# Expert weights in transfers of 2 MB with rows of 16 KB, in place of 1 MB with rows of 8 KB

## The diff under test

Two neighbouring slots are filled by one transfer of 2 MB, for which both sides are contiguous over 16 KB in a partition. Slots 0-1 take the first half of gate, 2-3 that of up, 4-5 and 6-7 the second halves, 8-9 and 10-11 the halves of down. To make down's rows contiguous, a partition takes two neighbouring rows of down, and the transpose of the hidden activations reads every second column (`mid[:, c::2]`). A pair of slots is freed once for both halves: gate and up after 32 matmuls in place of 16, down after 16 in place of 8. TensorE waits for 2 MB of gate and 2 MB of up before the first matmul on them. Expert 0 is loaded in 2 MB transfers; expert 1's gate and up come in halves of 1 MB, each behind its own signal, and its down in 2 MB. The last expert's down stays in column blocks.

```diff
-        wd_v = wd.rearrange("e (f p) n -> e f p n", p=P)
+        wd_v = wd.rearrange("e (f p c) n -> e f p (c n)", p=P, c=2)
...
+        LOADS = [("gate", 0, 0), ("up", 0, 2), ("gate", 1, 4), ("up", 1, 6), ("down", 0, 8), ("down", 1, 10)]
...
+        def last_use(kind, s):
+
+            return s // 4 * 4 + 3 if kind != "down" else s + 1
...
             def expert_chunks(n, e, ends=False):
...
+                for kind, a, s in LOADS:
+                    if ends and kind == "down":
+                        for c in (2 * a, 2 * a + 1):
+                            sp.wait_ge(freed[last_use(kind, s)], n)
+                            sp.dma_start(ring[:, 8 + c, :].rearrange("p (f n) -> p f n", f=4),
+                                         wd_end[e, :, :, c * 512:(c + 1) * 512]).then_inc(arrived[8 + c], 16)
+                        continue
+                    w_v = {"gate": wg_v, "up": wu_v, "down": wd_v}[kind]
+                    src = w_v[ds(e, 1), a, :, :].rearrange("o p n -> (o p) n")
+                    if in_halves(n) and kind != "down":
+                        for half in range(2):
+                            sp.wait_ge(freed[4 * a + 2 + half], n)
+                            sp.dma_start(ring[:, s + half, :], src[:, half * 2048:(half + 1) * 2048]
+                                         ).then_inc(arrived[s + half], 16)
+                        continue
...
+                        sp.wait_ge(freed[last_use(kind, s)], n)
+                    sp.dma_start(ring[:, s:s + 2, :].rearrange("p a n -> p (a n)"), src).then_inc(arrived[s], 16)
...
+                    for m in range(4):
+                        g, half = m // 2, m % 2
+                        s = 4 * g + half
+                        if in_halves(n) and half == 1:
+                            landed(s, 0)
+                            landed(s + 2, 0)
+                        else:
+                            landed(4 * g, n)
+                            landed(4 * g + 2, n)
...
+                                    xgT[:, 4 * m + c, q, :],
+                                    ring[:, s:s + 3:2, c * FF + hh * 256:c * FF + (hh + 1) * 256],
+                                    start=(m == 0 and c == 0), stop=(m == 3 and c == 3))
+                        if half == 1 or n_is_first(n):
+                            mm.then_inc(freed[s + 2], 1)
...
-                        mm = nc.tensor.transpose(ps_mid[:, c * P:(c + 1) * P], mid[:, c * P:(c + 1) * P], ident[:, :])
+                        src = mid[:, c * P:(c + 1) * P] if ends and q == QUAD - 1 else mid[:, c::2]
+                        mm = nc.tensor.transpose(ps_mid[:, c * P:(c + 1) * P], src, ident[:, :])
...
-                        s = chunk_landed(8 + f, n)
+                        s = 8 + f
+                        landed(8 + f // 2 * 2, n)
...
-                        mm.then_inc(freed[s], 1)
+                        if f % 2 == 1:
+                            mm.then_inc(freed[s], 1)
```

More of the change, by code:

```diff
@@ L262, in build, with chunk_used, in_halves @@
         wu_v = wu.rearrange("e (g p c) n -> e g p (c n)", g=2, c=8)
-        wd_v = wd.rearrange("e (f p) n -> e f p n", p=P)
[L267 to L274, removed]
+        wd_v = wd.rearrange("e (f p c) n -> e f p (c n)", p=P, c=2)
+        LOADS = [("gate", 0, 0), ("up", 0, 2), ("gate", 1, 4), ("up", 1, 6), ("down", 0, 8), ("down", 1, 10)]
         def landed_before(s):
             return W_CHUNKS // RAW if s < RAW else 0
-        def chunk_used(eng, j, items):
+        def chunk_used(eng, s, items):
             if not (isinstance(items, int) and items <= 0):
-                eng.wait_ge(freed[slot_of(j)], items)
-        def signal_of(j):
-            return slot_of(j + 1 if CHUNKS[j][0] == "gate" else j)
+                eng.wait_ge(freed[s], items)
+        def last_use(kind, s):
+            return s // 4 * 4 + 3 if kind != "down" else s + 1
+        def in_halves(n):
+            return isinstance(n, int) and n == 1
         def n_is_first(n):
@@ L350, in expert_chunks @@
             def expert_chunks(n, e, ends=False):
-                for j, (kind, a, c0) in enumerate(CHUNKS):
-                    s = slot_of(j)
+                for kind, a, s in LOADS:
[13 more added lines that the diff above has]
+                        continue
                     if n_is_first(n) and s < RAW:
-                        sp.wait_ge(w_lo, W_CHUNKS - RAW + s + 1)
+                        sp.wait_ge(w_lo, W_CHUNKS - RAW + s + 2)
                     elif n_is_first(n):
@@ L1157, in gather, with landed @@
                     mm.then_inc(x_ps, 1)
-            def chunk_landed(j, n):
-                s = slot_of(j)
+            def landed(s, n):
                 pe.wait_ge(arrived[s], 16 * (landed_before(s) + n) + 16)
-                return s
             def combine(rows, pairs, adds, banks):
@@ L1181, in end_down @@
             def end_down(c, n):
-                s = chunk_landed(8 + c, n)
+                s = 8 + c
+                landed(s, n if c % 2 == 0 else 0)
                 if c < 2:
@@ L1217, in quad @@
                     wait(pe, mid_done, n)
[L1220 to L1223, removed]
+                    for m in range(4):
[7 more added lines that the diff above has]
+                            landed(4 * g + 2, n)
                         if q == 0:
-                            pe.wait_ge(x_sb, 8 * i + j + 2)
+                            pe.wait_ge(x_sb, 8 * i + 2 * m + 2)
                         for c in range(4):
@@ L1229, in quad @@
                                     ps_gu[hh * SLOTS:(hh + 1) * SLOTS, :].rearrange("p (a f) -> p a f", a=2),
[L1230 to L1235, removed]
+                                    xgT[:, 4 * m + c, q, :],
[3 more added lines that the diff above has]
+                            mm.then_inc(freed[s + 2], 1)
+                        if n_is_first(n) and m < 2:
+                            gather(0, range(4 + 2 * m, 6 + 2 * m))
                     if combines:
```

## The program it belongs to

```python
def moe_ffn(h, router_w, router_b, w_gate, w_up, w_down):   # h: 256 tokens x 2048
    ...                                                      # grouped top-2 routing
    def expert_block(args):
        xblk, e = args
        return (jax.nn.silu(xblk @ w_gate[e]) * (xblk @ w_up[e])) @ w_down[e]
        # w_gate[e], w_up[e]: 2048 x 512, w_down[e]: 512 x 2048
    ...
# in the layer:
h = layer_norm(DEEPNORM_ALPHA * h + mix, ln_mix_g[i], ln_mix_b[i])
ffn = moe_ffn(h.reshape(B * L, D_MODEL), router_w, router_b, moe_w_gate[i], moe_w_up[i], moe_w_down[i])
h = layer_norm(DEEPNORM_ALPHA * h + ffn, ln_ffn_g[i], ln_ffn_b[i])
```

## Where the time went without the edit

| what | before |
|---|---|
| median of three runs | 1335.57 us |
| profiled execution | 1331.04 us |
| its span | 1329.2 us |
| TensorE (PE) busy | 1211.5 us, 91% |
| VectorE, ScalarE, GpSimd busy | 33%, 19%, 21% |
| L1228, gate and up matmuls | 456.2 us busy |
| L1276, down matmuls | 219.7 us busy |
| L1172, combine matmuls | 115.2 us busy |
| PE busy, 520 to 1240 us | 109 to 110 of each 120 us |
| DMA rate, 400 to 1240 us | 420 to 422 GB/s |
| DMA rate, 370 to 400 us | 357 GB/s |
| weight transfers of the experts | 384 of 1 MB, issue to landing 20.0 to 24.7 us |

### Its profile

The page is one execution under the profiler, slowest core; times in us unless marked ns, Lnnn a source line. Parts: engine busy times, 40 slices in busy tenths (PEclk is TensorE's granted clock), DMA queues, the critical chain, the costliest instruction groups (busy, mean ns, idle before and its releaser), DMA issues.

```text
span 1329.2 us, 16046 instructions
## 1 busy us (share of the span) xinstructions
PE 1211.5 (91%) x6107; PEld 635.2 (48%) x6107; DVE 433.6 (33%) x872; ACT 249.2 (19%) x318; POOL 279.7 (21%) x122
## 2 busy tenths in 40 slices
PE   6999999999799998899799989989997998889895
PEld 5999996687443432343234324323432432243232
DVE  2899999501920221212021220202121221202026
ACT  4554553432310110010001001000100100010001
POOL 6999997187200000000000000000000000000001
PEclk9999998999899999999999999999999999999998
DMA  9666656055579999999999999999999999999995
GB/s 287 193 169 189 167 180 261 32 190 206 238 307 421 422 421 420 422 421 422 422 422 422 421 423 422 422 421 422 422 422 422 422 422 422 422 421 419 422 415 192
DMA packets 129737, 464.74 MB, mean 350 GB/s; under 512 B 7329, under 2 KB 74913, under 8 KB 78241
## 3 DMA queue, kind: packets, MB, share of 16 engines
q1 hardware_dynamic: 129698, 464.21, 88.1%
HBM read 462.09 MB, written 2.10 MB: 349 GB/s over the span
## 4 chain that ended last, share of the span: by engine, by line
DMA 48%; PE 29%; POOL 13%; issue 4%; DVE 4%; SPq 1%; ACT 1%; POOLq 0%; DVEq 0%; ACTq 0%
DMA ring<-in_wu 48%; PE ps L1228 14%; POOL ring_r L433 10%; PE ps L1090 5%; PE ps L1276 3%; PE ps L1172 2%; POOL terms L440 1%; PE ps L1153 1%; POOL terms L443 1%; SPq L368 1%; DMA ring<-in_w 1%; PE ps L1040 1%; PE ps L1192 1%; PE ps L1065 1%; PE ps L1205 0%
## 5 line engine op out<-in xcount | busy, mean ns | idle before, releaser
L1228 PE MATMUL ps<-ring,gain_bias 128*64 128x512 f32 x2048 | 456.2, 596 | 63.1 <-DMA ring<-in_wu 60.5
L1228 PEld LDWEIGHTS ps<-ring,gain_bias 128*64 128x64 f32 x2048 | 151.8, 137 | 361.3 <-issue 359.8
L433 POOL TENSOR_TENSOR ring_r<-ring,ring_r 128x2048 fp32r<-128x2048 f32 x48 | 220.9, 4620 | 56.8 <-ACT ring_r L495 56.8
L1276 PE MATMUL ps<-ring,xT 128*64 128x512 f32 x992 | 219.7, 596 | 4.7 <-DVE xT L904 4.7
L458 POOL TENSOR_TENSOR rstd<-mv,minus_half 128x1 f32<-128x1 f32 (+1 forms) x3 | 1.8, 601 | 978.3 <-DVE mv L963 965.3
L899 DVE TENSOR_TENSOR xT<-xT,ps 128x256 f32<-128x256 f32 x32 | 13.5, 422 | 468.1 <-ACT xT L581 468.1
L682 DVE SCALAR_TENSOR_TENSOR ps<-u,par,ps 128x256 f32<-128x256 f32 x384 | 151.9, 483 | 0.0
L1019 PE MATMUL ps<-x_hi,ring_r 128*128 128x272 f32 x1024 | 136.4, 291 | 13.2 <-ACT ring_r L495 12.3
L1019 PEld LDWEIGHTS ps<-x_hi,ring_r 128*128 128x128 f32 x1024 | 132.6, 190 | 13.6 <-ACT ring_r L495 12.3
L1276 PEld LDWEIGHTS ps<-ring,xT 128*64 128x64 f32 x992 | 68.5, 137 | 143.0 <-issue 135.2
L1172 PE MATMUL ps<-xT,pickT 128*128 128x512 f32 x240 | 115.2, 612 | 0.0
(11 more groups left out here) (158 smaller groups left out, 659.3 us busy)
## 6 DMA issues: line engine op xcount, KB each, us to landing
ring<-in_wg SPq DMA_DIRECT2D x128, 1024.0 KB, 22.5
ring<-in_wu SPq DMA_DIRECT2D x128, 1024.0 KB, 24.7
ring<-in_wd SPq DMA_DIRECT2D x128, 1024.0 KB, 20.0
ring<-in_w SPq DMA_DIRECT2D x48, 1024.0 KB, 6.0
xT<-in_xT SPq DMA_DIRECT2D x2, 1088.0 KB, 8.5
h<-in_x SPq DMA_DIRECT2D x1, 2048.0 KB, 7.6
gain_bias<-in_ln_g SPq DMA_DIRECT2D x2, 1024.0 KB, 9.2
gain_bias<-in_ln_b SPq DMA_DIRECT2D x2, 1024.0 KB, 7.7
```

The source lines that it names most:

```text
L433: nc.gpsimd.tensor_tensor(ring_r[:, lo_slot(c), :], ring[:, raw_slot(c), :], ring_r[:, hi_slot(c), :].bitcast(f32), ALU.subtract).then_inc ...
L1228: mm = nc.tensor.matmul(ps_gu[hh * SLOTS:(hh + 1) * SLOTS, :].rearrange("p (a f) -> p a f", a=2), xgT[:, g * 8 + c0 + c, q, :], ring[:, s: ...
L1276: mm = nc.tensor.matmul(ps_y[g * SLOTS:(g + 1) * SLOTS, nb, :], midT[:, f % 2, (f // 2) * SLOTS:(f // 2 + 1) * SLOTS], ring[:, s, g * 1024 ...
```

## Expected

The prediction took the kernel as bound by the rate of weight transfers from expert 1 to expert 30. About 15 us gained less 3.7 in the tail gave about 11 us off: 1325 us, range 1317 to 1336.

## Timing with the edit

Faster: a run takes 0.53% less time than it did.

The changed kernel takes 1327.05 us (median of 8 runs, 1323.82 to 1329.99) where before takes 1333.9 us (median of 8 runs, 1330.94 to 1335.86). The ratio is 0.9947 with an interval of 0.9936 to 0.9958, so about 7.1 us are gained (0.0053 of 1333.9), 0.42% to 0.64% by the interval. The profiled execution took 1325.36 us with a span of 1323.6 us.

What follows compares the result with a forecast made beforehand.

Steps and rivals of the forecast that it cites:

- The cost of a packet: Weight transfers, steady part: an estimated 9 ns a packet; a 16 KB row saves about 10 ns of 621, or 1.6%.
- the rival that they move no faster: 16 KB rows cut into 8 KB packets or engines byte-bound; with tail and late frees adding 8 us, 1344 us; slower 0.07.
- The total of that gain: Experts' weight transfers: 0.5 us saved an expert, about 15 us over thirty.
- TensorE can follow: Matmuls keep up with the faster weight transfers, since TensorE waited 60.5 us for weights before.
- Coarse signals cost nothing in the steady part: Steady experts: 7.3 us of matmuls instead of 3.67 cost little, leaving some 22 us to land; 4 MB needs about 10.
- The tail gives 3.7 us back: After expert 30's last weights land, 7.3 us of matmuls remain in place of 3.65, losing 3.7 us.
- Expert 1 in halves keeps the start as it is: Start: loading expert 1 in halves leaves the start unchanged, so no cost was counted there.
- the line of 0.5% that the chances were given for: Whole kernel: faster by over 0.5% had chance 0.66, within 0.5% 0.27, slower 0.07.

## Afterwards

### Why the prediction was right on the rate and too low on the price

The main cause of the outcome is the length of the rows. With 16 KB per partition in place of 8 KB the transfers of the expert weights ran at 428 to 429 GB/s in place of 422, and from expert 1 to expert 30 the kernel is bound by that rate: an expert took 29.43 us in place of 29.88. That it is the rows and not the number of transfers was shown by two kernels. Transfers of 2 MB cut into pieces of 8 KB ran at 422 GB/s and took 1340.47 us, 0.5% above before; transfers of 1 MB with rows of 16 KB ran at 428 GB/s and took 1327.31 us, as the change with its 1327.05. In the first of the two, gate and up still came from 16 KB in one piece for each partition, so a long source alone does not bring the gain.

Point by point:

- **The cost of a packet** was estimated from the slower stretch of 2 KB column blocks at 9 ns, and a gain of 1.6% followed. This was right. In 100 us before moved 42.18 MB, the change 42.86, 1.6% more; the rows of 16 KB stayed whole, in 2616 packets, and the rival that they move no faster did not come true. Per engine a 2 MB transfer took 4.97 us and then 4.89 (100 us x 2.097 / 42.18 and / 42.86), 79 ns less for eight large packets and one small one. Two kernels tell the kinds apart: large rows of 8 KB with half the small packets moved 42.21 MB, rows of 16 KB with the full number of small packets 42.85, so nearly all of the 79 ns, about 10 ns a packet, belongs to the large ones. The prediction had charged the small packets the same as the large ones; this did not show in the sum.
- **The total of that gain** was put at 15 us, thirty times 0.5; unrounded, 1.6% of 29.8 us is 0.48, and thirty of those are 14.3. By the periods in the traces, 0.45 us an expert over the 29 from expert 1's last landing to expert 30's, it was 13.1 us. The term was a little too large.
- **TensorE can follow**: right. The rate stayed at 427 to 429 GB/s from 400 to 1240 us, and TensorE still waited 45.6 us for weights, after 60.5 us before.
- **Coarse signals cost nothing in the steady part**: right. There were 21.6 us from issue to landing, and from 400 to 1240 us the engines' DMA share was 1.01, so the queue never ran dry.
- **The tail gives 3.7 us back**: right in the first trace. From the matmuls behind expert 30's last landing to the end it was 66.2 us before and 69.7 with the change. With the last two experts' second halves of gate and up in 1 MB pieces it was 66.6 us from the landing. In a second trace of the change it was 71.3 us, since TensorE's granted clock fell after the wait before those matmuls (0.66 from 1254 to 1258 us) and they took 8.78 us in place of 7.09. In the kernel with 1 MB transfers and rows of 16 KB they took 8.78 us too. This addition the prediction did not have.
- **"Expert 1 in halves keeps the start as it is"** was the step that failed. The change issues gate's two halves before up's, and gate's second half waits for expert 0's next matmuls; up's first half, whose slot is free, stands behind it for 6 us. The queue ran dry: 117 GB/s from 8 to 12 us behind the first gate matmul, against 344 before. By expert 11 the change had gained 2.6 us since the first gate matmul (324.77 us against 327.40), where ten experts at 0.45 us should have given 4.5; so the start cost 1.9 us (1.6 by a second trace of each kernel). The bytes agree: in the 30 us from that matmul on the change moved 302 GB/s and before 329, 0.81 MB less, which take 1.9 us at 428 GB/s. With the halves issued gate, up, gate, up (in a kernel that also had a finer tail) those 324.77 us became 322.95.

The sum as measured is then 13.1 us less 1.9 at the start and 3.5 in the tail, 7.7 us, in the first pair of traces, and 13.0 less 1.6 and 5.1, 6.3 us, in a second pair; the timed runs gave 7.1, where 11 had been forecast. That 1325 us came within 2.1 us of the measured 1327.05 is in part luck: the drop was taken from 1335.57 us, the median of three runs of before, and the median of eight is 1333.9, 1.7 us lower. The gain of 0.53% is also close to the line of 0.5% that the chances were given for, which lies inside the interval of 0.42% to 0.64%.

The spans of the two pairs of traces differ by these stretches:

| us | first pair | second pair |
|---|---|---|
| start of the first gate matmul | 367.94 to 370.07, +2.1 | 367.43 to 368.02, +0.6 |
| from there to expert 30's last matmuls of gate and up | 895.10 to 883.86, -11.2 | 895.55 to 884.16, -11.4 |
| from there to the end | 66.16 to 69.67, +3.5 | 66.22 to 71.32, +5.1 |
| span | 1329.2 to 1323.6, -5.6 | 1329.2 to 1323.5, -5.7 |

The first line is not a fixed cost of the change: the same program showed both 370.07 and 368.02 us, with a granted clock of 0.91 and 1.00 from 240 to 260 us. That the change has no part in it is not shown, since both traces of before were early. Each trace is one execution, and both of before lie at the low end of its times (1331.04 us among 1330.94 to 1335.86), so their differences needn't be the 7.1 us of the ratio.

The Trainium skill, DMA: Bandwidth & Descriptors, section "Why small descriptors are slow (HBM only)", says that an engine pays a fixed number of cycles for each packet. The traces agree with a fixed price, and put it at about 10 ns for packets of 8 KB from HBM, where doing without half of them still gave 1.6%. The same page of the Trainium skill, section "Rules for kernel authors", advises at least 1 MiB a transfer over 128 partitions; here 1 MB over 64 alternate partitions was as fast as 2 MB over 128, as long as the rows were 16 KB.

### What to carry to other kernels

Where one queue of transfers sets the time, look at packets and their length before the size of a transfer: at 8 KB a row there was still 1.6% in longer rows, and nothing in fewer transfers. A coarser signal cost nothing where the queue held enough work ahead, and was paid for where it didn't: at the end, where twice the matmuls were left to do behind a last landing, 3.5 us were lost, so split the transfers there. And when pieces share one in-order queue, issue them in the order in which their slots come free; one wait out of order cost 1.6 to 1.9 us at the start.

### What the runs showed of the hardware

TensorE's granted clock fell after some of the longer waits of the changed kernel. From 520 to 1240 us it was 0.97 to 1.00 by stretches of 120 us, where before had 0.99 to 1.00. In the windows of the change's first trace, after a wait of 3.46 us that ended at 655.66 us, it was down to 0.50, the level of 1.2 GHz:

```profile
650.00:655.00 5.00, 2.20 (x12) 0.46 (x8) 1.23 (x1) 1.02 (x1) 0.00 (x0) 0.97 1.00 426
655.00:660.00 5.00, 4.34 (x12) 1.46 (x14) 0.00 (x0) 0.00 (x0) 0.00 (x0) 0.50 1.04 442
```

Expert 10's 64 matmuls of gate and up took 16.9 us there, in place of 13.9. This cost nothing, as the DMA column shows: the queue stayed full. In the tail, where TensorE sets the end, the same thing cost 1.7 us in the change's second trace, after a wait of 2.71 us, and in the kernel with 1 MB transfers and rows of 16 KB, after one of 2.69 us, and nothing in the change's first trace, after one of 2.69 us as well. What makes the difference between two such waits was not settled.
